# Attention, projections and convolution in one stage of 256 steps, V and ones as 64-column stationary tiles

**Profiler page.** The page is one execution under the profiler, slowest core; times in us unless marked ns, Lnnn a source line. Parts: engine busy times, 40 slices in busy tenths (PEclk is TensorE's granted clock), DMA queues, the critical chain, the costliest instruction groups (busy, mean ns, idle before and its releaser), DMA issues.

```text
span 1306.7 us, 24165 instructions; the slowest of 8 cores (1297.8 to 1306.7 us)
## 1 busy us (share of the span) xinstructions
PE 1086.0 (83%) x7770; PEld 543.0 (42%) x7770; DVE 521.6 (40%) x857; ACT 606.6 (46%) x1296; POOL 380.3 (29%) x470
## 2 busy tenths in 40 slices
PE   3776599499999799887853338989999999999998
PEld 1443344244444344436751114434444444444443
DVE  2566412602020202325876644516163351624416
ACT  3455699498989532128964435630202112021120
POOL 5446625700000100003554420041514325142240
PEclk9888599698989799998985559979999999999999
DMA  9831206000000000004000017342232122332006
GB/s 120 122 60 34 41 4 97 1 2 2 2 2 2 1 1 1 1 1 67 3 2 1 1 40 165 118 65 33 33 58 39 33 34 33 45 51 35 2 1 258
DMA packets 51303, 52.48 MB, mean 40 GB/s; under 512 B 28272, under 2 KB 38768, under 8 KB 51184
## 3 DMA queue, kind: packets, MB, share of 16 engines
q0 software_dynamic: 20800, 27.76, 14.7%
q1 hardware_dynamic: 30384, 23.19, 6.4%
HBM read 64.01 MB, written 8.39 MB: 55 GB/s over the span
## 4 chain that ended last, share of the span: by engine, by line
PE 65%; ACT 9%; DVE 9%; issue 7%; POOL 5%; DMA 3%; DVEq 0%; ACTq 0%; POOLq 0%; SPq 0%
PE p_psU L1219 17%; PE p_psD L1231 17%; PE p_ps_o L547 8%; PE p_ps_l L537 8%; PE p_psX L731 4%; PE p_psC L722 3%; ACT s_PT L589 2%; PE p_psZ L698 2%; POOL s_yg L1074 2%; DVE s_x L1160 1%; DVE s_attn L625 1%; ACT s_scr L1143 1%; ACT s_scr L979 1%; DMA s_xb<-x 1%; DMA s_xt<-x 1%
## 5 line engine op out<-in xcount | busy, mean ns | idle before, releaser
L1249 DVE TENSOR_TENSOR s_x<-s_x,p_psD 128x512 f32<-128x512 f32 x256 | 175.6, 687 | 270.7 <-PE p_psD L1231 270.3
L589 ACT ACTIVATE s_PT<-p_ps_l 128x512 bf16<-128x512 f32 x512 | 254.0, 895 | 28.5 <-PE p_ps_l L537 26.1
L1240 ACT ACTIVATE s_rl<-p_psU 128x512 bf16<-128x512 f32 x128 | 76.4, 597 | 344.7 <-PE p_psU L1219 340.6
L1219 PE MATMUL p_psU<-s_hT,s_wup 128*128 128x512 bf16 x1024 | 225.2, 382 | 1.6 <-DVE s_hT L1155 1.6
L1231 PE MATMUL p_psD<-s_wdn,s_actT 128*128 128x512 bf16 x1024 | 222.3, 379 | 0.0
L537 PE MATMUL p_ps_l<-s_QT,s_KT 96*128 96x512 bf16 x512 | 198.0, 390 | 2.5 <-DMA s_QT<-s_Qtm 2.5
L1206 POOL TENSOR_TENSOR s_actT<-s_rl 128x512 bf16<-128x512 bf16 x128 | 133.0, 1039 | 122.6 <-ACT s_rl L1240 118.5
L547 PEld LDWEIGHTS p_ps_o<-s_Vt,s_PT 128*128 128x128 bf16 x2048 | 101.9, 98 | 133.3 <-issue 129.7
L1219 PEld LDWEIGHTS p_psU<-s_hT,s_wup 128*128 128x128 bf16 x1024 | 100.6, 98 | 124.8 <-issue 5.7
L547 PE MATMUL p_ps_o<-s_Vt,s_PT 128*128 128x65 bf16 x2048 | 148.1, 195 | 4.3 <-ACT s_PT L589 1.5
L1231 PEld LDWEIGHTS p_psD<-s_wdn,s_actT 128*128 128x128 bf16 x1024 | 100.4, 98 | 120.7
(11 more groups left out here) (217 smaller groups left out, 1462.1 us busy)
## 6 DMA issues: line engine op xcount, KB each, us to landing
s_xt<-x SPq DMA_DIRECT2D x16, 512.0 KB, 3.9
s_wup<-w_up POOLq DMA_DIRECT2D x8, 1024.0 KB, 11.0
s_wdn<-w_dn POOLq DMA_DIRECT2D x8, 1024.0 KB, 10.0
out<-s_x SPq DMA_DIRECT2D x16, 512.0 KB, 2.8
s_xb<-x POOLq DMA_DIRECT2D x16, 256.0 KB, 8.2
s_wB<-w_in POOLq DMA_DIRECT2D x8, 256.0 KB, 12.5
s_wo<-w_out POOLq DMA_DIRECT2D x8, 256.0 KB, 10.0
s_wB<-w_in POOLq DMA_DIRECT2D x8, 128.0 KB, 5.8
```

Of the source, the lines that this page charges most:

```text
L589: A.activation(PT[i % NPT][:], ps_l[i % NPL][:], AF.Exp, scale=96 ** -0.5).then_inc(a_E, 1)
L1219: ins = T.matmul(psU[iu % 4][:], lhsT=wup[sl][:, dc, tk(fc)], rhs=hT[:, dc, tb * 512:(tb + 1) * 512], start=dc == 0, stop=dc == 7)
L1240: A.activation(rl[iu % 2][:], psU[iu % 4][:], AF.Relu).then_inc(a_rl, 1)
L1249: V.tensor_tensor(x1[:, t, cs], x1[:, t, cs], psD[n % 4][:], ALU.add).then_inc(v_acc, 1)
```

**Starting point.**

| | before |
|---|---|
| time, median of 3 | 1308.72 us (1308.69 to 1309.62) |
| profiled execution, its own time | 1307.72 us |
| span of its slowest core, core 4 | 1306.7 us |
| PE, matmuls busy | 1086.0 us, 83% |
| PE, weight loads busy | 543.0 us, 42% |
| ScalarE busy | 606.6 us, 46% |
| VectorE busy | 521.6 us, 40% |
| GpSimd busy | 380.3 us, 29% |

**Task.**

```python
h = rms_norm(x, ln_mix_g)
proj = h @ w_in
c_q, c_kv, k_pe, z, xbc, dt_raw = jnp.split(proj, split_idx, axis=-1)

def attend(qb):
    logits = jnp.einsum('bqhd,bkhd->bhqk', qb, k).astype(jnp.float32) * scale
    p = jax.nn.softmax(logits, axis=-1).astype(v.dtype)
    return jnp.einsum('bhqk,bkhd->bqhd', p, v)

attn = rms_norm(attn, attn_out_norm_g)
xbc = lax.conv_general_dilated(xbc, conv_w, window_strides=(1,), padding=[(2, 2)],
        dimension_numbers=('NWC', 'WIO', 'NWC'), feature_group_count=SSM_CONV_CH) + conv_b
xbc = jax.nn.silu(xbc)
# the two scans give y, then
y = y.reshape(b, s, SSM_INNER) * jax.nn.silu(z)
x = x + jnp.concatenate([attn, ssm], axis=-1) @ w_out
x = x + jnp.square(jax.nn.relu(rms_norm(x, ln_mlp_g) @ w_mlp_up)) @ w_mlp_down
```

**Change tried.** One stage of 256 steps takes the place of two. A step takes two heads, 512 queries and 128 keys: two logit products into a 1024-wide PSUM tile, one exponential of 1024 elements, and, for the step two before, four products that write the halves of two accumulators (partitions 0 to 63 and 64 to 127). Their stationary tiles are 64 columns wide, V of either head and then ones, and the exponentials are the moving 512 columns. The output so comes already transposed, with the sum of each query repeated down 64 partitions. Behind these products stand two matmuls of a list of units (projection, convolution, gate) in each step. SiLU is 0.5 x (1 + tanh(0.5 x)), with tanh on ScalarE and the rest on VectorE; the transposes of x and B are DMAs; the reciprocal of the sums, and the factor of the normalisation, take DMAs to DRAM and back. Weights come in blocks of 128 columns into six buffers. The softplus and the masks stand behind the merged stage. The scans' program is otherwise the same, with buffers at other places.

```diff
-                            A.mul(Vt[:, t, :, 0:64], psV[:].rearrange("p (h d) -> p h d", d=64), rxs[:, t, 2:3]).then_inc(a_V, 1)
+                            A.mul(Vt[:, t, :, 0:3:2, :], psV[:].rearrange("p (h e d) -> p h e d", e=2, d=64), rxs[:, t, 2:3]).then_inc(a_V, 1)
...
-                    G.memset(Vt[:, :, :, 64:65], 1.0).then_inc(g_ones, 1)
+                    G.memset(Vt[:, :, :, 1, :], 1.0).then_inc(g_ones, 1)
...
+            N_IT, NP = 256, 16
+            CC = [0, 1, 2, 3, 6, 7, 4, 5]
+
+            base = []
+            for i in range(8):
+                for j in range(4):
+                    base.append(("x", i, j))
+                    if i > 0:
+                        base.append(("c", i - 1, j))
+            for t in range(4):
+                base += [("z", t, 0), ("c", 7, t)]
+            base += [("z", t, 0) for t in range(4, NT)]
+            SIZE = {"x": 8, "c": 5, "z": 8, "n": 4}
+
+            units, ustep, quota, left, nn = [], [], [], 0, 0
+            pos_b, step = 0, 0
+            while pos_b < len(base) or nn < 4 or left:
+                q = 0 if step < 8 else 2 if step < N_IT + 2 else 5
+                if N_IT > step >= 16 and step % 16 == 2:
+                    q += 2
+                if N_IT > step >= 16 and step % 16 == 3:
+                    q -= 2
+                done = 0
+                while done < q:
+                    if left == 0:
+                        if nn < 4 and step >= 64 * (nn + 1) + 13:
+                            units.append(("n", nn, 0))
+                            nn += 1
+                        elif pos_b < len(base):
+                            units.append(base[pos_b])
+                            pos_b += 1
+                        else:
+                            break
+                        ustep.append(0)
+                        left = SIZE[units[-1][0]]
+                    left -= 1
+                    done += 1
+                    if left == 0:
+                        ustep[-1] = step
+                quota.append(done)
+                step += 1
+            STEPS = len(quota) + 14
+            quota += [0] * 14
...
+            def fill():
+                for n, (kind, a, b) in enumerate(units):
+                    if n >= 2:
+                        T.wait_ge(v_F, n - 1)
+                    ps = psF[n % 2]
+                    if kind == "x":
+                        if b == 0:
+                            T.wait_ge(g_w, a + 1)
+                        for dc in range(8):
+                            ins = T.matmul(ps[:], lhsT=wR[:, a % 6, dc, :], rhs=hT[:, dc, b * 512:(b + 1) * 512], start=dc == 0, stop=dc == 7)
+                            if dc == 7:
+                                ins.then_inc(p_F, 1)
+                            yield
+                    elif kind == "c":
+                        if b == 0:
+                            T.wait_ge(g_dg, a + 1)
+                            T.wait_ge(g_pad, 2)
+                        T.wait_ge(v_F, uid["x", a, min(b + 1, 3)] + 1)
+                        for k in range(5):
+                            ins = T.matmul(ps[:], lhsT=dg[:, a % 2, k, :], rhs=raw[a % 2][:, b * 512 + k:b * 512 + k + 512], start=k == 0, stop=k == 4)
+                            if k == 4:
+                                ins.then_inc(p_F, 1)
+                            yield
+                    elif kind == "z":
+                        if a == 0:
+                            T.wait_ge(g_w, 12)
+                        for dc in range(8):
+                            ins = T.matmul(ps[:].rearrange("p (b n) -> p b n", n=128), lhsT=hT[:, dc, tk(a)], rhs=wR[:, 2:6, dc, :], start=dc == 0, stop=dc == 7)
+                            if dc == 7:
+                                ins.then_inc(p_F, 1)
+                            yield
+                    else:
+                        T.wait_ge(g_sq, 4 * (a + 1))
+                        for jt in range(4):
+                            for hp in range(4):
+                                ins = T.matmul(ps[:, jt:jt + 1], lhsT=QT[:, 2 * hp + 1, tk(4 * a + jt)], rhs=ones_b[:, 0:1], start=hp == 0, stop=hp == 3)
+                            if jt == 3:
+                                ins.then_inc(p_F, 1)
+                            yield
+
+            def pe2():
+                for i in range(2):
+                    T.wait_ge(d_QT[i], 16 * NT // 2)
+                T.wait_ge(a_KT, NT)
+                T.wait_ge(g_ones, 1)
+                filler = fill()
+                for step in range(STEPS):
+                    if step < N_IT:
+                        P, kt = divmod(step, 16)
+                        qc, hp = divmod(P, 4)
+                        if step >= 2:
+                            T.wait_ge(a_E, step - 1)
+                        for e in range(2):
+                            ins = T.matmul(psL[step % 2][:, e * 512:(e + 1) * 512], lhsT=KT[:, 2 * hp + e, tk(kt)], rhs=QT[0:96, 2 * hp + e, qsl(qc)],
+                                           start=True, stop=True)
+                        ins.then_inc(p_L, 1)
+                    for i in (step - 3, step - 2):
+                        if not 0 <= i < N_IT or (i % 16 == 0) != (i == step - 3):
+                            continue
+                        P, kt = divmod(i, 16)
+                        hp = P % 4
+                        T.wait_ge(a_E, i + 1)
+                        if kt == 0 and P > 0:
+                            T.wait_ge(v_ev, P)
+                        for e in range(2):
+                            T.matmul(psO[0][64 * e:64 * e + 64, :], lhsT=Vt[:, kt, hp, 2 * e, :], rhs=PT[i % NPT][:, e * 512:(e + 1) * 512],
+                                     start=kt == 0, stop=kt == 15)
+                        for e in range(2):
+                            ins = T.matmul(psO[1][64 * e:64 * e + 64, :], lhsT=ones_b[:, 0:64], rhs=PT[i % NPT][:, e * 512:(e + 1) * 512],
+                                           start=kt == 0, stop=kt == 15)
+                        ins.then_inc(p_PV, 1)
+                    for _ in range(quota[step]):
+                        next(filler)
+
+            def act2():
+                A.wait_ge(a_KT, NT)
+                for step in range(STEPS):
+                    if step < N_IT:
+                        A.wait_ge(p_L, step + 1)
+                        if step >= NPT:
+                            A.wait_ge(p_PV, step - NPT + 1)
+                        A.activation(PT[step % NPT][:], psL[step % 2][:], AF.Exp, scale=96 ** -0.5).then_inc(a_E, 1)
+                    for n in ends.get(step - 2, []):
+                        if units[n][0] in "cz":
+                            k = sidx[units[n]]
+                            A.wait_ge(v_F, n + 1)
+                            if k > 0:
+                                A.wait_ge(v_silu, k)
+                            A.activation(tt[:], xb2[k % 2][:], AF.Tanh).then_inc(a_th, 1)
...
+                for step in range(STEPS):
+                    for n in ends.get(step - 1, []):
+                        kind, a, b = units[n]
+                        V.wait_ge(p_F, n + 1)
+                        if kind == "x":
+                            V.tensor_tensor(raw[a % 2][:, 2 + b * 512:2 + (b + 1) * 512], psF[n % 2][:], rxbc[:, b * 512:(b + 1) * 512], ALU.mult).then_inc(v_F, 1)
+                        elif kind == "c":
+                            k = sidx[units[n]]
+                            if k >= 2:
...
+                    for n in ends.get(step - 3, []):
+                        kind, a, b = units[n]
+                        if kind in "cz":
+                            k = sidx[units[n]]
+                            V.wait_ge(a_th, k + 1)
+                            if kind == "z":
+                                out = z_tile(a)
+                                V.scalar_tensor_tensor(out, tt[:].rearrange("p (c n) -> p c n", n=128), 1.0,
+                                                       xb2[k % 2][:].rearrange("p (c n) -> p c n", n=128), ALU.add, ALU.mult).then_inc(v_silu, 1)
+                            else:
+                                if a in (4, 5, 6, 7) and b == 0:
+                                    V.wait_ge(d_xst[CC[a] - 4], 64)
+                                out = BCT[:, CC[a] % 4, b * 512:(b + 1) * 512]
+                                V.scalar_tensor_tensor(out, tt[:], 1.0, xb2[k % 2][:], ALU.add, ALU.mult).then_inc(v_silu, 1)
...
+                    P = pair_at(step, 17)
+                    if P is not None:
+                        V.wait_ge(p_PV, 16 * (P + 1))
+                        if P > 0:
+                            V.wait_ge(v_mul, P)
+                        V.tensor_copy(oA[:], psO[0][:])
+                        V.tensor_copy(oB[:], psO[1][:]).then_inc(v_ev, 1)
+                    P = pair_at(step, 21)
+                    if P is not None:
+                        V.wait_ge(d_rt, 32 * (P + 1))
+                        if P > 0:
```

(159 more changed lines are left out.)

933 lines of the change are left out of this document (363 added, 570 removed).

**Estimate beforehand.** TensorE was taken as the bound: 371 us for 256 steps, about 20 for leftovers and the last normalisation and about 10 of exposed setup make 401 us against 434, saving 33; predicted 1275 us, range 1228 to 1338.

**After the run.** Change in run time: +5.9%.

The kernel takes 1387.07 us (median) against 1308.7 us; the ratio is 1.059, 95% interval 1.0562 to 1.0618. The ratios here leave disturbed runs out, and where a ratio stands with a time, the time is the ratio times the 1308.5 us of before.

A forecast was written before the change was run, and what follows sets the result against it.

The forecast's parts named there:

- the half-array products run in pairs: Merged stage, each step: four 64-column-stationary products run in pairs, making a step 6 x 216 ns = 1.30 us, 256 steps 332 us.
- The strongest case for slower: Merged stage: the two halves do not overlap, a step costs 1.73 us, the kernel about 1347 us; no separate chance given.
- ScalarE stays under TensorE: Merged stage: exponentials, 254 us in all, and 48 tanh calls at 0.5 us each stay under TensorE's 332 us.
- Halving the calls: ScalarE's exponentials, 254 us in all: half as many calls lower their fixed cost per call; no size given.
- some 10 us of masks and softplus appear behind the stage: Behind the merged stage: about 10 us of mask and softplus setup that used to hide under the convolution.
- the scans and the MLP stay: Outside the merged stage: the scan and the MLP keep their time.
- the way into and out of the half-array form: Each step: emptying the pipeline twice would add 0.33 us; half is taken, estimated, giving 1.45 us a step, 371 us.
- the step that put the round trips through memory only behind the stage: Behind the steps: about 20 us of leftover fillers and the last pair's normalisation through four memory round trips.
- no cost at the start: Start of the merged stage: the prediction names no wait there and adds no time for one.
- The rivals in the forecast: Merged stage: pipeline empties in full at both changes, about 1319 us, chance 0.2; or halves do not overlap, about 1347 us.
- 371 + 20: Merged stage: 371 us for 256 steps at 1.45 us, then about 20 us of leftover fillers and last normalisation.
- the 33 us that were forecast: Merged stage with the setup behind it: 401 us against 434 us for the old stages saves 33 us.

**Why the prediction was wrong.**

1275 us were forecast, range 1228 to 1338, and 1387 us measured.

The main cause of the slowdown is two DMA stores in pieces of 4 bytes. The factor that normalises the attention output goes to DRAM as 512 such pieces for each block of 512 queries, and a trip to DRAM and back takes 24.5 us, of which VectorE waits 16 to 24; the row of scales that ends the stage ahead goes as 2048 pieces. With the factor stored in pieces of 16 bytes, and no other DMA changed, the kernel took 1320 us instead of 1387; with the row of scales in pieces of 64 bytes as well, and its store issued 5 us later, it took 1308 us, equal to the kernel before (ratio 0.9999). That is all of the 79 us.

- **Right: the half-array products run in pairs.** The forecast had two products with 64-column stationary tiles side by side on the array. Four products take 0.55 us where one after the other they would take 0.86. The strongest case for slower, eight full matmuls a step and 1347 us, did not come about. Where the Trainium skill, "TensorEngine Tiling (Array Packing)", section Tiling Modes, says that column tiles work in parallel and that a change of mode drains the engine, the trace agrees: the pairs overlap, and 0.23 us a step are lost around them.
- **Right in its outcome, wrong in its reason: ScalarE stays under TensorE.** An exponential of 1024 elements takes 1.02 us and a tanh 0.62, not 0.5; ScalarE is busy 288 of the stage's 505 us and waits for the logits. Halving the calls did not lower the exponentials, as the forecast had it: 254.0 us in 512 calls before, 261.7 in 256 after.
- **Right: some 10 us of masks and softplus appear behind the stage, and the scans and the MLP stay.** The stretch from the stage's end to the output projection grew by 9.1 us; one half of an MLP block takes 27.63 us as before.
- **Mis-sized: the way into and out of the half-array form.** The forecast added 0.15 us a step, half of what emptying the pipeline at both changes would cost, and 0.23 were measured: 1.52 us a step instead of 1.45, about 19 us in 256 steps. With V and ones as one 128-column tile the step was 1.30 us and the kernel 1361 us, 26 us faster than the change; of the 58 us that the steps promised, 11.8 went to waits for two more copies per head pair and 8.6 to longer waits in the trips.
- **Failed: the step that put the round trips through memory only behind the stage, about 20 us for leftover products and "the last pair's normalisation through four memory round trips".** The trip of the factor occurs once per query block. Three times it falls inside the stage, where VectorE waits in order with the filler evictions behind that wait: TensorE stood idle for 55.2 us. The fourth made the end of the stage 48 us (from the last exponential at 608.6 to 657.0) where 20 had been put down.
- **Failed: no cost at the start.** The forecast had no term for it. TensorE waited 10.7 us for the first weight block, whose load (from 151.9 to 172.8 us) ran beside the 4-byte store of the scales (from 149.3 to 167.5).

The terms add up: 19 for the steps, 55 for the three trips, 28 for the end and 11 for the start are 113 us; the stage took 505 us where 371 + 20 had been forecast, 114 more.

That the stores are the cause, more than the place of the waits, shows in what helped little. With the factor loaded later into its own buffer, and used 30 steps behind its sums, the kernel still took 1365 us, and the store of the reciprocals behind it took 12 to 18 us instead of 2.1. With the load split in two halves of 64 partitions, a form that lands in 4.6 us elsewhere, the trips stayed at 22 to 24 us on the slowest core and the kernel took 1382 us in its one run. The rivals in the forecast were all on TensorE; none read the access patterns of the new DMAs.

With both stores mended the kernel equals the one before and does not gain the 33 us that were forecast: the stage then takes 424 us instead of 391. About 21 us of that are the steps (392 us from the first logits to the last exponential, where 371 were forecast) and 12 the end (32 us instead of 20).

**What to carry to other kernels.**

Before merging stages, list every DMA that the merged stage waits for, with the size of its contiguous pieces on the DRAM side, and put each wait on the engine that meets it in order: here a trip of 24.5 us stopped TensorE for 17 to 18 us in the middle of the stage, three times, and not only at its end. A transposing store can often be made contiguous by choosing which columns the producing matmul takes, here every fourth query. A change of form inside the steady loop is paid in every step, so a 128-column tile made of two halves is worth a try before two 64-column ones. Read the same DMA on more than one core before deciding which of two is the slow one.

**What the runs showed of the hardware.**

- A store of 2 KB to DRAM in 512 pieces of 4 bytes and the 256 KB load behind it took 24.4 to 24.9 us together in all four trips of the slowest core, 21 to 26 us on all cores. With 128 pieces of 16 bytes they took 9 to 13 us on the core traced, the store 2.5 to 4.9 and the load 5.5 to 8.3. The Trainium skill, "DMA: Bandwidth & Descriptors", section Specifications, says that below 512 bytes a DMA reads, changes and writes back; no run here shows that, and both sizes lie below the limit, yet 16-byte pieces were far cheaper than 4-byte ones.
- Such stores of two neighbouring cores seem to take turns. On the core of a pair that issued first the store landed after 8 to 10 us and the load behind it took 14 to 17; on the other the store took 15 to 19 us and the load 5 to 9 (15 of the 16 trips of the four pairs). So what holds the load of the first core may well be its neighbour's store and not its own. This is read from the trace; no run moved the stores of a pair apart.
- The core's own DMA engines are not what is full: between 291.5 and 298.3 us, while the first store of core 1 was under way (289.88 to 298.33), the profile of that core has no DMA packet at all. What the two cores share, the memory behind them or something else, stays open.
- The effect reaches other queues: the weight loads of GpSimd's queue landed in 10.6 to 16.0 us in the median on the eight cores with the row of scales stored in 4-byte pieces and in 6.0 to 7.8 with 64-byte pieces. That store itself landed after 13 to 20 us and then after 1.4 to 1.5; it was also issued some 5 us later, which was not tried by itself.
- Two 64-column products on the two halves of the array take little more than the time of one, and going into and out of that form among 128-column products costs about 0.1 us each way (0.53 and 0.55 us for pairs worth 0.43).
